# A gated decoder layer on eight cores: four whole fp32 panels are split into high and low parts

## The chip, the cores and the metric

One Trainium2 chip, all 8 cores. Each core computes 64 of the 512 token rows from its own copy of the weights; nothing is exchanged between cores. The time is that of the slowest core, in microseconds (us) on the device. Engines: TensorE (PE; PEld is its weight load), VectorE (DVE), ScalarE (ACT), GpSimd (POOL) and SyncE (SP, which issues the loads).

## The reference

One decoder layer, sequence 512, width 1024, all in fp32. Cut to what matters:

```
proj = rmsnorm(x) @ w_in -> b_a, c_a, h_a (512 each), q, k, v (512 each), qi, ki, wi, qm (512), gate_logits (3 x 1024)
y_a = (b_a * causal_dwconv3(c_a * h_a)) @ w_a_out
y_b = dsa_attention(q, k, v, qi, ki, wi) @ w_b_out        # top 128 of 512 keys by an index score, 8 heads, softmax
y_m = cross_attention(rmsnorm(qm), mem @ w_mem_kv) @ w_m_out   # 256 memory tokens: km, vm
merged = sigmoid(ga) * y_a + sigmoid(gy) * y_b + sigmoid(gm) * y_m
x = x + merged @ w_o
x = x + (silu(gate) * val) @ w_down,  [gate, val] = causal_dwconv3(rmsnorm(x) @ w_up)
```

## The kernel before

The weights stream in as 76 panels, nearly all of 1 MB (128 partitions x 2048 numbers). A panel holds 4 k-tiles of 512 columns of a weight matrix (or 8 of 256), so one product with 512 columns and 1024 rows takes two panels. A core multiplies its own 64 rows and 4 rows before them (68 in all) with most panels; with k, v, km and vm it multiplies all tokens.

There are two ways to multiply a panel.

In parts: ScalarE rounds the panel to float32r (`whi`, line 877, two pieces of 1024 columns), VectorE subtracts it from the panel (`wlo`, line 1082, two pieces, each waiting for the high piece), and TensorE does three matmuls for each k-tile: high x high, high x low, low x high (lines 1224 to 1226, called by `own_rows`). There are four buffers for the parts; a new panel's high part waits until TensorE has used the panel four places earlier among the split ones (`wait_used`).

Whole: TensorE multiplies the panel where it lies as fp32 (`own_rows_whole`, line 1264; the profile shows each such matmul as two instructions, so 8 for a panel). `whole(panel)` says which panels are so. Before the change these are the even up panels, the down panels, and of the input projection ("gy", 0), ("gy", 1), ("c", 0), ("c", 1).

`plan()` writes one list of steps, and every engine walks it in order, doing its own share of each step. An engine's queue is thus this list. For each panel p in turn, `plan` first adds the split of the panel three places on (N_SPLIT - 1) and then the products of panel p. Into this it weaves: "topk" rounds (16, VectorE, two scans of 512 scores each), "features" of the memory (high on ScalarE, low on VectorE), "squares" and "chain norm" (the row norms of qm, km; the norm writes `qn` on VectorE, and the "turn" after it is TensorE's transposes of `qn`), "score", "exp", "normalise", "turn" and "av" of the 8 heads and of the two memory units (`prob`, `far`: VectorE reads the score bank at line 1151). After the "h" product VectorE multiplies it into `c_tok` (line 955), which TensorE turns ("turn", ("u",)). After "av" 7 VectorE makes `yb_lo` (line 1159), for which TensorE waits before the next "av".

The order of the steps before, from the last value product on (lo: with its low part behind it):

```
v 3 | topk 4 | qm 0 | features 5, 6 | topk 5 | split km 0 + lo | qm 1 | features 7, 8 | topk 6 | squares qm |
split km 1 + lo | gy 0 | topk 7 | split vm 0 + lo | gy 1 | chain norm qm | topk 8 | split vm 1 + lo |
km(0) | turn qm | topk 9, 10 | squares km 0 | km(1) | topk 11 | chain norm km 0 | topk 12 | squares km 1 | split h 0 + lo |
vm(0) | topk 13 | turn km 0 | chain norm km 1 | topk 14 | vm(1) | topk 15 | turn km 1 | score 0, 1 | split h 1 + lo |
c 0 | exp 0, 1 | split b 0 + lo | c 1 | normalise 0, 1 | score 2, 3 | split b 1 + lo | h 0 ...
```

The raw panels lie in 10 slots, given by `place`. The load of a panel (SyncE's queue, in order) waits until the panel before it in its slot is done with: for a split one until its low part is made, for a whole one until TensorE has used it.

Of the kernel before, what the change touches and what calls it, by code (L numbers as in the profile page):

```python
# [66 lines left out]

def whole(panel):

    return panel[0] == "up" and panel[1] % 2 == 0 or panel[0] == "down" or panel in (("gy", 0), ("gy", 1), ("c", 0), ("c", 1))  # L70


def plan():

    panels = [(kind, i) for kind in ("k", "qi", "q", "v", "qm", "gy", "km", "vm", "c", "h", "b") for i in range(2)]
    panels += [("gy", 2), ("gy", 3)] + [(kind, i) for kind in ("ga", "gm") for i in range(4)]
    panels += [(kind, i) for i in range(2) for kind in ("wa", "wy", "wm")] + [("wo", i) for i in range(4)]
    for j in range(FT // 2):
        panels += [("up", 2 * j), ("up", 2 * j + 1)] + [("down", j - LAG)] * (j >= LAG)
    panels += [("down", d) for d in range(FT // 2 - LAG, len(DOWN))]  # L80

    at_unit = {("vm", 1): (0, 1), ("c", 1): (2, 3), ("h", 1): (4, 5), ("b", 1): (6, 7), ("gy", 2): (8,), ("gy", 3): (9,)}
    steps, agenda = [], []

    def add(*s):
        steps.extend(s)

    def later(products, *s):

        agenda.extend([products, x] for x in s)  # L90

    def product(*s):
        add(s)
        for entry in agenda:
            entry[0] -= 1
        for entry in [e for e in agenda if e[0] <= 0]:
            add(entry[1])
            agenda.remove(entry)

    def chain(key):  # L100
        if key == ("k", 0, 0):
            later(1, ("squares", key))
        else:
            add(("squares", key))
        if key != ("k", 1, TB // 2 - 1):
            later(2, ("chain norm", key))
        later(7 if key == ("k", 1, TB // 2 - 1) else 5 if key[0] == "k" else 4, ("turn", key))

    indexer = [("idx", h) for h in range(IH)]
    rounds = [("topk", r) for r in range(TOPK // 8)]  # L110
    add(("consts",), ("features", 0), ("split first", 0), ("split first", 1), ("features", 1))
    add(*(("split first", q) for q in range(2, 4)), ("features", 2), ("split", 1), ("split low", 1),
        ("features", 3))
    for p, (kind, i) in enumerate(panels):
        if kind == "k":

            if i == 1:
                continue
            order = [(half, 2 * pair + b) for pair in range(TB // 2) for half in range(2) for b in range(2)]
            for n, (half, b) in enumerate(order):  # L120
                if n == 2:
                    add(("norm", 0), ("norm", 1))
                if n == 4:
                    add(("norm", 2), ("norm", 3), ("split", 2), ("split low", 2))
                if n == 5:
                    add(("features", 4), ("norm", TB))
                if n == 6:
                    add(("factors",), ("split", 3), ("split low", 3))
                product("product", ("k", half, b // 2), b % 2)
                if b % 2 == 1:  # L130
                    chain(("k", half, b // 2))
            add(("split", N_SPLIT), ("split low", N_SPLIT))
            continue
        if (kind, i) == ("wo", 3):
            add(("turn", ("x2", 0)))
        if (kind, i) == ("up", 1):
            add(("turn", ("x2", 1)))
        if (kind, i) == ("qi", 0):
            add(("gate scale",))
        late = low_last if (kind, i) == ("up", 1) else []  # L140
        low_last = []
        add(*late)
        if p + N_SPLIT - 1 < len(panels) and not whole(panels[p + N_SPLIT - 1]):
            add(("split", p + N_SPLIT - 1))
            low_last = [("split low", p + N_SPLIT - 1)]
            if (kind, i) == ("up", 0):
                low_last = [steps.pop()] + low_last
            elif (kind, i) == ("q", 0):
                behind_turns, low_last = [steps.pop()] + low_last, []
            elif (kind, i) not in (("wm", 0), ("wm", 1), ("wo", 0), ("wo", 1), ("wo", 2)):  # L150
                add(*low_last)
                low_last = []
        if kind in ("v", "km", "vm"):

            for t in range(TB if kind == "v" else MB) if i == 1 else ():
                if (kind, t) == ("v", 1):
                    add(("norm", TB + 1), ("norm", TB + 2))
                for part in range(2):
                    product("product", (kind, t), part)
                    for _ in range(2 if kind == "v" and t < 2 else 1):  # L160
                        add(*(indexer or rounds)[:1])
                        del (indexer or rounds)[:1]
                if kind == "km":
                    chain(("km", t))
        elif kind == "qi":
            product("product", ("qi",), i)
            if i == 0:
                later(1, ("key factors",))
            else:
                product("product", ("ki",), 0)  # L170
                add(("index keys",), ("causal",), ("chain norm", ("k", 1, TB // 2 - 1)), ("index keys low",))
                later(1, ("turn", ("qi", 0)), ("turn", ("qi", 1)))
                behind_turns = []
        elif kind in ("q", "qm", "c", "h", "b"):
            product("product", (kind,), i)
            if kind == "q":
                add(*behind_turns)
                behind_turns = []
            if kind == "q" and i == 1:
                add(indexer.pop(0))  # L180
            elif kind == "qm":
                add(("features", 5 + 2 * i), ("features", 6 + 2 * i), rounds.pop(0))
            if kind in ("q", "qm") and i == 1:
                chain((kind,))
            if (kind, i) == ("h", 1):
                later(1, ("turn", ("u",)))
                later(6, ("short conv",))
            if (kind, i) == ("b", 1):
                later(5, ("turn", ("b",)), ("short conv low",))
        elif kind[0] == "g":  # L190
            product("product", (kind, i // 2), i % 2)
            if kind == "gy" and i < 2:
                add(rounds.pop(0))
        elif kind in ("wa", "wm", "wy"):
            product("product", (kind, i), 0)
            if kind == "wm":
                later(1, ("turn", ("mg", i)))
            add(*low_last)
        elif kind == "wo":
            product("product", ("wo", i % 2), i // 2)  # L200
            add(*low_last)
        elif kind == "up":
            product("product", ("up", i // 2), i % 2)
            if i == 1:
                add(("sum of squares",))
            if i == 2:
                add(("row factors",))
            if i % 2 == 1:
                j = i // 2
                if j > 0:  # L210
                    add(("silu", j - 1))
                later(1, ("up back", j))
                if j < FT // 2 - 1:
                    later(3, ("hidden", j))
                    later(4)
                else:
                    later(1, ("silu", j))
                    later(2, ("hidden", j))
        else:
            product("down", i)  # L220
        if (kind, i) in at_unit:
            units = at_unit[kind, i]
            add(*(("score", u) for u in units))
            later(1, *(("exp", u) for u in units))
            later(2, *(("normalise", u) for u in units))
            later(4, *(("turn", ("p", u)) for u in units))
            later(5, *(("av", u) for u in units))
    assert not rounds and not agenda
    return panels, steps
# [26 lines left out]
def hybrid_layer(nc, x, x_features, x_rows, row_features, row_pos, mem, mem_features, columns, panel_weights, out):  # L256
# [4 lines left out]
    panel_at = {p: n for n, p in enumerate(panels)}  # L261
    N_DOWN = len(DOWN)
    split_panels = [p for p in range(len(panels)) if not whole(panels[p])]
    split_at = {p: n for n, p in enumerate(split_panels)}

# [1359 lines left out]
```

How the kernel before makes its waits and increments, by code:

```python
        def wait_used(eng, p):  # L501
            key = completed[panels[p]]
            if key is True:
                eng.wait_ge(panel_used, silent.index(panels[p]) + 1)
            elif key[0] == "rows turned":
                eng.wait_ge(turn_ready, turn_of[key[1]] + 1)
            else:
                eng.wait_ge(bank_ready, use_of[key] + 1)
# [8 lines left out]
        def wait_piece(eng, p, piece):  # L518
            who = piece_engine[2 * p + piece]
            eng.wait_ge(lo_done[who], count(piece_engine, who, 2 * p + piece))
# [1 line left out]
        def wait_bank_read(eng, n):  # L523
            who = last_reader[n]
            eng.wait_ge(bank_read[who], count(last_reader, who, n))
# [1 line left out]
        def wait_turn_read(eng, n):  # L528
            who = turn_reader[n]
            eng.wait_ge(turn_read[who], count(turn_reader, who, n))
# [47 lines left out]
            def load_panel(p):  # L578
                k, n = source[p].shape[1:]
                if there_before[p] is not None and whole(panels[there_before[p]]):
                    wait_used(sp, there_before[p])
                elif there_before[p] is not None:
                    for who in ("dve", "pool"):
                        sp.wait_ge(lo_done[who], count(piece_engine, who, 2 * there_before[p] + 1))
                elif place[p] == N_RAW:
                    sp.wait_ge(bank_ready, use_of["v", TB - 1] + 1)
                elif place[p] == N_RAW + 1:
                    sp.wait_ge(s_ready, IH + LAST_S + 1)
                elif place[p] == N_RAW + 4:
                    sp.wait_ge(merged_done, 4)
```

## Time and profile before

| | us |
|---|---|
| median of 2 runs | 300.32 (299.89 to 300.75) |
| the profiled execution, its own time | 299.93 |
| its span on the slowest core (core 5) | 298.1 |
| spans of the cores | 294.9 to 298.1 |
| busy: TensorE, VectorE, ScalarE | 277.7 (93%), 234.4 (79%), 168.9 (57%) |
| data loaded | 85.26 MB, mean 286 GB/s |

All numbers of a trace are from one execution, on its slowest core. "Busy" of TensorE is modelled, as its matmuls are pipelined; where one matmul follows the other without a gap, the distance of two starts is the better measure. The granted clock of TensorE was 1.00 (full, 2.4 GHz) in all the stages used here.

### The profile page before, as it was taken

Reading aid. Unit: us, or ns where it says so; the run is one execution under the profiler, and the core shown is the slowest. Engines: PE = TensorE matmul, PEld = TensorE weight load, DVE = VectorE, ACT = ScalarE, POOL = GpSimd, SP = SyncE. Lnnn points to the kernel's source line nnn. Section 1 sums busy time; section 2 is a strip of 40 time slices with the busy share of each in tenths; the row PEclk is TensorE's granted clock in tenths of the full one; section 3 lists DMA queues with packets and bytes.
Section 4 is the critical chain, followed back from the end, with each engine's and each line's share of the span. In section 5 each row is a group of like instructions: output and inputs, shape, how many; then the busy total and the mean of one; then the engine's idle time right before and its main releaser. Section 6 shows DMA issues by size and latency. Waiting matters only on the chain.

```text
span 298.1 us, 4849 instructions; the slowest of 8 cores (294.9 to 298.1 us)
## 1 busy us (share of the span) xinstructions
PE 277.7 (93%) x1790; PEld 202.7 (68%) x1790; DVE 234.4 (79%) x452; ACT 168.9 (57%) x285; POOL 30.8 (10%) x37
## 2 busy tenths in 40 slices
PE   0579999999999999999999999988999999999995
PEld 0469985778745886355665665654999997788832
DVE  3465789997699999997998889997477889766354
ACT  3567996984295154786894987851464435321011
POOL 2001667051004040000000000000000000000000
PEclk9999999999999999999999999999999999999999
DMA  6999979994048950999999999999989999999941
GB/s 150 304 324 320 258 285 342 296 345 167 4 160 318 306 200 29 356 319 328 332 345 334 352 351 345 351 340 346 329 301 336 321 334 340 345 344 343 349 157 35
DMA packets 13350, 85.26 MB, mean 286 GB/s; under 512 B 1548, under 2 KB 1804, under 8 KB 3984
## 3 DMA queue, kind: packets, MB, share of 16 engines
q1 hardware_dynamic: 12840, 83.83, 83.9%
q0 software_dynamic: 272, 1.05, 1.2%
q8 instruction: 14, 0.23, 0.3%
q10 hardware_dynamic: 216, 0.09, 0.1%
q14 instruction: 8, 0.07, 0.1%
HBM read 84.70 MB, written 0.26 MB: 285 GB/s over the span
## 4 chain that ended last, share of the span: by engine, by line
PE 65%; DVE 21%; DMA 4%; ACT 4%; issue 3%; SPq 1%; DVEq 0%; ACTq 0%
DVE wlo L1082 12%; PE bank L1224 12%; PE bank L1226 12%; PE bank L1225 12%; PE bank L1271 7%; PE bank L1572 6%; PE bank L1264 5%; DMA raw<-panel 4%; ACT whi L877 2%; PE bank L1243 2%; PE bank L1293 2%; PE bank L1297 2%; PE bank L1298 2%; PE bank L1496 1%; DVE prob L1069 1%
## 5 line engine op out<-in xcount | busy, mean ns | idle before, releaser
L1082 DVE TENSOR_TENSOR wlo<-raw,whi 128x1024 fp32r<-128x1024 f32 (+1 forms) x96 | 110.8, 1200 | 13.9 <-ACT whi L877 12.9
L877 ACT ACTIVATE whi<-raw 128x1024 fp32r<-128x1024 f32 (+1 forms) x96 | 94.4, 1035 | 4.9 <-PE bank L1226 3.1
L1271 PE MATMUL bank<-x_t,raw 128*128 128x66 f32 x352 | 55.1, 251 | 1.8 <-DVE xo_lo L1009 1.5
L1271 PEld LDWEIGHTS bank<-x_t,raw 128*128 128x128 f32 x352 | 51.9, 190 | 2.7 <-issue 2.5
L1224 PE MATMUL bank<-whi,xn_hi 128*128 128x256 f32 (+1 forms) x96 | 31.6, 329 | 13.2 <-DVE wlo L1073 11.1
L1224 PE MATMUL bank<-whi,xo_hi 128*68 128x512 f32 (+2 forms) x96 | 35.1, 369 | 0.0
L1226 PE MATMUL bank<-wlo,xo_hi 128*68 128x512 f32 (+2 forms) x96 | 33.9, 357 | 0.0
L1225 PE MATMUL bank<-whi,xo_lo 128*68 128x512 f32 (+2 forms) x96 | 33.9, 357 | 0.0
L1225 PE MATMUL bank<-whi,xn_lo 128*128 128x256 f32 (+1 forms) x96 | 31.1, 324 | 0.0
L1226 PE MATMUL bank<-wlo,xn_hi 128*128 128x256 f32 (+1 forms) x96 | 31.1, 324 | 0.0
L1224 PEld LDWEIGHTS bank<-whi,xn_hi 128*128 128x128 f32 x96 | 18.6, 194 | 15.1 <-issue 10.0
L688 POOL TENSOR_TENSOR c_stats<-c_stats,m_half 128x8 f32<-128x8 f32 (+3 forms) x8 | 17.8, 2223 | 53.5 <-DVE c_stats L945 53.5
L1293 PE MATMUL bank<-whi,xo_hi 128*66 128x256 f32 x72 | 22.5, 313 | 0.0
L1297 PE MATMUL bank<-whi,xo_lo 128*66 128x256 f32 x72 | 22.5, 312 | 0.0
L770 ACT ACTIVATE u_tok<-bank 66x256 f32<-66x256 f32 x11 | 4.2, 380 | 30.2 <-PE bank L1298 26.3
L1298 PE MATMUL bank<-wlo,xo_hi 128*66 128x256 f32 x72 | 20.2, 281 | 0.0
L1225 PEld LDWEIGHTS bank<-whi,xn_lo 128*128 128x128 f32 x96 | 18.7, 194 | 1.5
L1226 PEld LDWEIGHTS bank<-wlo,xn_hi 128*128 128x128 f32 x96 | 18.6, 194 | 1.4
L1224 PEld LDWEIGHTS bank<-whi,xo_hi 128*68 128x68 f32 (+1 forms) x96 | 13.3, 138 | 8.1 <-issue 1.6
L1226 PEld LDWEIGHTS bank<-wlo,xo_hi 128*68 128x68 f32 (+1 forms) x96 | 13.2, 138 | 6.6
L1572 PE MATMUL bank<-raw,hid 128*64 128x512 f32 x76 | 17.6, 600 | 0.0
L1225 PEld LDWEIGHTS bank<-whi,xo_lo 128*68 128x68 f32 (+1 forms) x96 | 13.3, 139 | 5.6
(208 smaller groups left out, 480.1 us busy)
## 6 DMA issues: line engine op xcount, KB each, us to landing
raw<-panel SPq DMA_DIRECT2D x71, 1024.0 KB, 10.4
raw<-panel SPq DMA_DIRECT2D x4, 512.0 KB, 11.7
x_tok<-x SPq DMA_DIRECT2D x4, 512.0 KB, 17.5
raw<-panel SPq DMA_DIRECT2D x2, 592.0 KB, 22.1
x_feat<-x_features SPq DMA_DIRECT2D x1, 1024.0 KB, 15.4
mem_feat<-mem_features SPq DMA_DIRECT2D x1, 1024.0 KB, 9.1
mem_tok<-mem POOLq DMA_DIRECT2D x1, 1024.0 KB, 14.4
x_feat<-x_features SPq DMA_DIRECT2D x2, 256.0 KB, 5.5
```

Source lines behind the costliest of these rows:

```text
L688: pool.tensor_tensor(st[:, 16:16 + n], st[:, 8:8 + n], m_half[0:rows, 0:n], ALU.pow).then_inc(c_pow, 1)
L877: act.activation(whi[split_at[p] % N_SPLIT][:, sl], raw[place[p]][:, sl], ACT.Copy)\
L1082: dve.tensor_tensor(wlo[at][:, sl], raw[place[p]][:, sl], whi[at][:, sl], ALU.subtract)\
L1224: pe.matmul(o, a[0], b[0], start=start, stop=False)
L1225: pe.matmul(o, a[1], b[0], start=False, stop=False)
L1226: return pe.matmul(o, a[0], b[1], start=False, stop=stop)
L1264: last = pe.matmul(ps[0:R, :], xo[:, 4 * part + k, :], w[:, k, :], start=(part, k) == (0, 0), stop=(part, k) == (1, 3))
L1271: return pe.matmul(ps[:, c * UPR:(c + 1) * UPR], w[:, k, c * P:(c + 1) * P], x2_t[:, k, :], start=start, stop=stop)
L1293: pe.matmul(tb[0:UPR, 0:COLS], x2_hi[:, k, :], w[0][:, k, :], start=k == 0, stop=False)
L1297: pe.matmul(tb[0:UPR, 0:COLS], x2_lo[:, k, :], w[0][:, k, :], start=False, stop=False)
L1298: last = pe.matmul(tb[0:UPR, 0:COLS], x2_hi[:, k, :], w[1][:, k, :], start=False, stop=k == KD - 1)
L1572: last = pe.matmul(s_bank[half][c * OWN:(c + 1) * OWN, :], hid[:, k0 + c, :], w[:, c, at], start=d == 0, stop=d == (N_DOWN - 2, LATE_DOWN[ ...
```

## The change

Two places in `plan()`. `whole()` no longer names gy 0, gy 1, c 0 and c 1, so that these four panels are split like their neighbours and multiplied by `own_rows`. And for the kinds v, km and vm, when the second panel's turn comes, the split step just added (high and low) is taken off the list and put back behind all products of that kind. That concerns gy 0 (now behind the v products), c 0 (behind km) and h 0 (behind vm; it was ahead of vm before). gy 1 and c 1 get their splits from the next panel's turn, directly behind.

```diff
@@ whole
-    return panel[0] == "up" and panel[1] % 2 == 0 or panel[0] == "down" or panel in (("gy", 0), ("gy", 1), ("c", 0), ("c", 1))
+    return panel[0] == "up" and panel[1] % 2 == 0 or panel[0] == "down"
@@ plan
         if kind in ("v", "km", "vm"):
 
+            behind = []
+            if i == 1:
+                behind = [steps.pop() for _ in range(2)]
             for t in range(TB if kind == "v" else MB) if i == 1 else ():
                 if (kind, t) == ("v", 1):
                     add(("norm", TB + 1), ("norm", TB + 2))
@@
                 if kind == "km":
                     chain(("km", t))
+            add(*reversed(behind))
```

The order of the steps that follows from it:

```
v 3 | topk 4 | split gy 0 + lo | split gy 1 + lo | qm 0 | features 5, 6 | topk 5 | split km 0 + lo | qm 1 | ... as before ... |
km(1) | topk 11 | chain norm km 0 | topk 12 | squares km 1 | split c 0 + lo | split c 1 + lo |
vm(0) | topk 13 | turn km 0 | chain norm km 1 | topk 14 | vm(1) | topk 15 | turn km 1 | split h 0 + lo | score 0, 1 | split h 1 + lo |
c 0 ... as before
```

With four more split panels the buffers of the parts are given on in another turn: km 0's parts wait for qm 0 to be used (before: for the first v panel), km 1's for qm 1, vm 0's for gy 0, vm 1's for gy 1, c's for km. The slots of the raw panels change too: vm 1 comes where gy 0 was, c 0 where gy 1 was, c 1 where km 0 was, h 0 where km 1 was, and so on; from ("up", 0) on a panel follows the same panel in its slot as before.

## Rows read from the trace of the kernel before

**Rows 1.** The page, chain of waits: share of the span by engine.

```profile
PE 65%; DVE 21%; DMA 4%; ACT 4%; issue 3%; SPq 1%; DVEq 0%; ACTq 0%
```

**Rows 2.** Stages: length, busy of each engine (instructions), granted clock, DMA share, GB/s.

```profile
93.00:110.00 17.00, 17.00 (x77) 13.60 (x77) 16.46 (x30) 6.23 (x8) 2.76 (x5) 1.00 0.88 287
...
118.00:140.00 22.00, 22.00 (x110) 10.88 (x108) 19.38 (x33) 16.62 (x29) 0.00 (x0) 1.00 0.97 325
140.00:160.00 20.00, 20.00 (x141) 12.36 (x140) 19.21 (x34) 17.37 (x32) 0.00 (x0) 1.00 1.01 336
160.00:180.00 20.00, 18.85 (x103) 12.07 (x98) 16.40 (x19) 14.73 (x20) 0.00 (x0) 1.00 1.01 349
```

**Rows 3.** The chain piece by piece, the whole fp32 products: start, us, what.

```profile
86.12 6.87 PE bank L1264 x16
...
117.64 7.01 PE bank L1264 x16
```

**Rows 4.** Timeline, TensorE: start, us, line, out<-in, count [idle before, releaser].

```profile
80.41 0.40 PE L1224 MATMUL bank<-whi,xo_hi 128*68 128x512 f32 x1
...
85.96 7.03 PE L1264 MATMUL bank<-raw,xo 128*68 128x512 f32 x16
...
98.45 0.41 PE L1243 MATMUL bank<-ident,qn 68*128 68x68 f32 x4
...
116.04 0.60 PE L1243 MATMUL bank<-ident,qn 128*128 128x128 f32 x4
...
124.59 1.08 PE L1496 MATMUL bank<-kT,qT 64*68 64x512 f32 x4
...
136.31 0.47 PE L1243 MATMUL bank<-ident,c_tok 68*128 68x68 f32 x4
...
144.51 1.08 PE L1490 MATMUL bank<-kmT,qmT 128*68 128x256 f32 x4
...
164.50 1.08 PE L1509 MATMUL bank<-prob_t,vm 128*128 128x68 f32 x8 [1.15 <-DVE yb_lo L1159]
```

**Rows 5.** Timeline, VectorE.

```profile
78.53 0.67 DVE L1132 MATCH_REPLACE8 work<-m,work 68x512 f32<-68x512 f32 x1
...
81.80 1.67 DVE L1033 SCALAR_TENSOR_TENSOR memn_lo<-mem_feat,cst,memn_hi 128x256 fp32r<-128x256 f32 x4 [2.59 <-ACT memn_hi L846]
...
91.05 2.35 DVE L1082 TENSOR_TENSOR wlo<-raw,whi 128x1024 fp32r<-128x1024 f32 x2
...
93.32 0.68 DVE L1131 MAX8 m<-work 68x8 f32<-68x512 f32 x1
...
97.11 0.68 DVE L1099 TENSOR_TENSOR qn<-bank,c_stats 68x512 f32<-68x512 f32 x1
...
113.53 0.69 DVE L1099 TENSOR_TENSOR qn<-bank,c_stats 128x512 f32<-128x512 f32 x1
...
119.63 0.68 DVE L1151 CUSTOM_DVE_ANT_0 prob<-far,bank 68x512 f32<-68x512 f32 x1 [0.19 <-DVE e_stats L1151]
...
132.46 0.74 DVE L955 SCALAR_TENSOR_TENSOR c_tok<-bank,n_stats,c_tok 68x512 f32<-68x512 f32 x1
...
139.66 2.36 DVE L1082 TENSOR_TENSOR wlo<-raw,whi 128x1024 fp32r<-128x1024 f32 x2 [1.22 <-ACT whi L877]
...
143.12 0.68 DVE L1151 CUSTOM_DVE_ANT_0 prob<-far,bank 68x512 f32<-68x512 f32 x1
...
163.93 0.43 DVE L1159 TENSOR_TENSOR yb_lo<-bank,yb_hi 128x272 fp32r<-128x272 f32 x1
```

**Rows 6.** Timeline, ScalarE.

```profile
80.61 0.69 ACT L732 ACTIVATE v<-bank,n_stats 128x512 f32<-128x512 f32 x1 [4.92 <-PE bank L1226]
81.19 1.70 ACT L846 ACTIVATE memn_hi<-mem_feat,cst 128x256 fp32r<-128x256 f32 x4
82.79 1.99 ACT L877 ACTIVATE whi<-raw 128x1024 fp32r<-128x1024 f32 x2
```

**Rows 7.** Stage in which the loads pause; columns as in rows 2.

```profile
215.00:220.00 5.00, 5.00 (x52) 5.00 (x51) 3.86 (x8) 2.50 (x4) 0.55 (x1) 1.00 0.71 257
```

## The prediction, made before the changed kernel was run

> **What bounds the kernel now.** I read the chain of waits first: 65% of it is TensorE and 21% VectorE [rows 1], so both set the end, in different stretches. The stage table comes next [rows 2]. In the three stages shown between 93 and 160 us TensorE is busy all the time, and VectorE nearly so: 16.46 of 17, 19.38 of 22, 19.21 of 20. A stretch in which two engines are both full has no engine that can take work for nothing. So the question is how far VectorE runs ahead of TensorE at the places where the two meet, and the two timelines tell that [rows 4, 5]. All four panels that change are handled between 79 and 128 us, inside that stretch.
>
> **The gain, on TensorE.** A plain fp32 product of one kind (two panels) takes 6.87 us for gy and 7.01 us for c [rows 3]. The same product in parts is 24 matmuls: the ones of qm start at 80.41 and the next product begins at 85.96, so 5.55 us [rows 4]. Saved: 1.3 + 1.4 = 2.7 us. Against this row I hold the Trainium skill, "TensorE: Matmul & The Clock Gate", section "Back-to-back issue gap": a lone 512-column matmul takes about 216 ns of array time, by which 24 would take 5.2 us and the gain over both kinds would be an estimated 3.4 us. The trace differs, with 231 ns each (5.55 over 24), and I go by it.
>
> **The cost, on the other two engines.** Each new panel needs its high part on ScalarE and its low part on VectorE. A low part is two instructions; back to back they take 2.27 us (91.05 until the next instruction at 93.32) [rows 5]. Four panels make 9.1 us on VectorE. The high parts take 1.99 us each [rows 6]; ScalarE has room: busy 6.23 of 17 and 16.62 of 22 us [rows 2].
>
> **Where gy's parts fall.** They stand after the last v product and the fifth top-k round. VectorE ends that round at 79.20 (78.53 + 0.67) and then idles until 81.80 [rows 5]. That idle time looks like room, but it isn't: the high parts stand on ScalarE behind the copy of the last v product, which runs from 80.61, and the next instruction starts at 81.19 [rows 6]. So the first high piece ends at about 82.2, and VectorE starts its first new low piece at 82.3 instead of the memory features at 81.80: 0.5 us later, with 4.54 us of new work, so everything behind it is 5.0 us late. What queues there is the memory features' low parts, the top-k rounds, the low parts of km and vm, and the norm of qm. TensorE finds the parts of gy in time (low parts ready by 86.9, gy starts at 85.96 and its second panel at 88.8) and is 1.3 us ahead after gy. But it needs km's second low part (now done at 93.3) and it turns qm at 98.45 [rows 4], while VectorE ends the norm of qm at 97.79 (97.11 + 0.68) [rows 5]. That lead is 0.66 us. With VectorE 5.0 us late the norm ends at 102.8. TensorE thus loses its 1.3 us and stands 4.3 us late, its waits here being some 5.6 us: about half before km's second part, half at the turn.
>
> **Where c's parts fall.** They stand behind the memory key products, ahead of the 14th top-k round, and h's first part moves from there to behind the last top-k round. Up to the last round VectorE has one panel more (7.3 us late), from the first attention score on two more (9.6 us late). The norm of the second km ends at 114.2 now (113.53 + 0.69) and TensorE turns it at 116.04: 1.8 us of lead. It goes to 121.5 against TensorE's 120.3: TensorE 5.5 us late, and after c's gain 4.1 us. Next, scores 2 and 3 wait until VectorE has read scores 0 and 1: 120.31 now (119.63 + 0.68) against TensorE's 124.59, 4.3 us of lead against a delay of 9.6: TensorE some 5 us late. Then comes the turn of u, which needs h's row times c: VectorE ends it at 133.2 now (132.46 + 0.74), TensorE turns at 136.31. The 3.1 us of lead are gone too: TensorE 6.5 us late. VectorE's one real pause there, 1.22 us ahead of 139.66, was a wait for ScalarE [rows 5]; with ScalarE's high part then ready it is filled, and VectorE is 9.6 - 1.2 = 8.4 us late from here. At 144.51 TensorE needs the score that VectorE reads from 143.12 (to 143.80): 0.7 us of lead, so 7.7 us late. At 164.50 it waits for yb's low part already now (1.15 us) [rows 4], which VectorE ends at 164.36 [rows 5]: here TensorE has no lead at all and takes over the whole delay, **8.4 us**.
>
> **After 164 us** TensorE is the bound again (18.85 of 20 us, the missing 1.15 being that wait) [rows 2] and has no slack to give back. The low parts behind are then paced by the buffers that TensorE frees, so they move with it.
>
> **The panel loads.** The slots of the four panels now come free when the low parts are made instead of when TensorE is done, and the loads behind are shifted by the same 5 to 9.6 us as VectorE. For the loads from the 25th panel on the order of who follows whom is the old one or an equal one. From 215 to 220 the DMA share is 0.71 with 1.00 of TensorE's clock [rows 7]: the queue runs empty once there and starts anew on slots that TensorE frees, so a backlog of before that doesn't reach the end. Cost: 0, with a bound of 3 us (what 1 MB takes at the 325 to 349 GB/s of the stages [rows 2]) if one panel came late where it is needed. The sum adds nothing for it, nor is there a gain to be had, since no wait of TensorE here is one for a load.
>
> **Sum.** 0.5 + 4 x 2.27 - 1.22 = 8.4 us; the 2.7 us saved on TensorE lie in its waits and don't shorten the end. The profiled execution took 299.93 us for a span of 298.1; with 8.4 us more: 308.3 us. The median of the two runs shown, 300.32, is 0.4 us above the profiled one; I stay with the latter. The bounds of the terms: no pause filled (9.6 us), or VectorE's idle 2.6 us before 81.80 used after all and the 0.5 us gone (5.3 us).
>
> **Rivals.**
> *The gain wins (faster).* If VectorE's lead hid all the new parts, TensorE's 2.7 us would remain: 297.2 us. For it: the parts are made up to four panels ahead of their use, and gy's are in time for it. Against it: the lead that counts is not that of the parts but that of the norms and score reads queued behind them. It is decided at the turn of qm: the norm would have to end by 97.2, so it could stand no delay whatever. 5%.
> *Less delay.* If the parts of gy started in the idle time at 79.20, that is before the copy of v, 3.1 us go back: 305.2 us. ScalarE's queue order in the code speaks against it. Some pause of VectorE that I take for fixed could also close. 12%.
> *The clock falls.* TensorE now waits some 3 us twice between 91 and 103 us. The granted clock is 1.00 throughout the stages, also in the one with the 1.15 us wait [rows 2, 4]; none of them has a wait this long. If it fell to the lower of its two levels, a product as long as km's (5.55 us for 24 matmuls [rows 4]) would take twice that; most of it would vanish in the later waits, but if it fell for the following vm products as well, TensorE would be 5 us behind VectorE: between 309 and 314 us, say 311.5. 8%. The Trainium skill, "TensorE: Matmul & The Clock Gate", section "HAM oscillation — how this bites in real kernels", says that matmul bursts split by long enough waits fall back to the half rate each time, and names the loss as time on top of the waits; by that rule this rival would be the likely one. No wait in this stretch of the trace of before tests it.
> *Loads bind.* One late panel: 3 us more, 311 us. The empty stretch at 215 speaks against it. 4%.
> *The sum as worked out:* 71%.
> That the products don't change at all is excluded, since the product branches on the same test as the plan.
>
> **How the numbers follow.** A measurement of this kernel can tell about 2% from no change, 6 us. The likeliest case gives 308.3 with about 1.5 us to each side. The range has to take in less delay (305.2) and the cheaper half of the clock rival: 304.5 to 311.5. Above 306.3 lie nearly all of the likeliest case, the clock and the loads: 0.80. Faster by over 2% means under 294.3, for which no rival has a mechanism; I leave 0.03 for what I don't see. The rest, 0.17, is within 2%: less delay, the gain case, and the low edge of the likeliest one.
>
> **What would show it.** In the profile after: VectorE without a pause from about 82 to 165 us; waits of TensorE for VectorE's low part of km, for qn (the norm), for score reads and for the turn of u, some 12 us in all; the c and gy products at 5.5 us instead of 6.9; yb's low part 8 to 9 us later than 164.36, and from there on the same distances as before. Wrong it would be if TensorE turned qm near 97, if VectorE had a pause of over 1 us before 165, or if the stretch from yb's low part to the end became shorter or longer than now by more than 1 us.

## The result: 309.54 us after, 300.32 us before

The changed kernel takes 309.54 us (309.06 to 310.02, two runs) against 300.32 us (299.89 to 300.75): ratio 1.0319, 95% interval 1.0282 to 1.0356, so slower. The prediction was 308.3 us with a range of 304.5 to 311.5. The profiled execution took 309.06 us, its span on the slowest core (core 2) was 307.3 us; the spans of the cores are 303.9 to 307.3. The intervals and ratios, here and below, leave out executions in which the cores of one die ran longer at a lower clock than the others; a median is of all runs where nothing else is said.

The page of the kernel after, chain of waits by engine, to hold against [rows 1]:

```profile
DVE 39%; PE 35%; DMA 12%; issue 4%; ACT 3%; SPq 3%; POOL 1%; DVEq 0%; ACTq 0%
```

TensorE had 65% of the chain and VectorE 21%; now VectorE has the larger part. The waits of TensorE between 79 and 175 us on core 2 (what waited, for what: us in total, times, longest):

```profile
PE bank L1228 <- DVE wlo L1086: 3.0, 1, 3.0
PE bank L1247 <- DVE qn L1103: 2.5, 1, 2.5
PE bank L1513 <- DVE yb_lo L1163: 1.7, 1, 1.7
PE bank L1494 <- DVE e_stats L1155: 0.9, 1, 0.9
PE bank L1247 <- DVE c_tok L959: 0.8, 1, 0.8
PE bank L1500 <- DVE e_stats L1155: 0.8, 2, 0.6
```

In the same stretch before, the only wait was the one for yb's low part, 1.2 us. Timeline of VectorE, core 2, to hold against [rows 5] (start, us, line, out<-in, count, [idle before, releaser]; line numbers of the new kernel are 4 higher, and those of the experiments further down 4 to 8 higher):

```profile
83.41 4.63 DVE L1086 TENSOR_TENSOR wlo<-raw,whi 128x1024 fp32r<-128x1024 f32 x4 [3.14 <-ACT whi L881]
87.96 1.67 DVE L1037 SCALAR_TENSOR_TENSOR memn_lo<-mem_feat,cst,memn_hi 128x256 fp32r<-128x256 f32 x4
...
103.26 0.68 DVE L1103 TENSOR_TENSOR qn<-bank,c_stats 68x512 f32<-68x512 f32 x1
...
115.91 4.62 DVE L1086 TENSOR_TENSOR wlo<-raw,whi 128x1024 fp32r<-128x1024 f32 x4
...
121.95 0.69 DVE L1103 TENSOR_TENSOR qn<-bank,c_stats 128x512 f32<-128x512 f32 x1
...
130.27 0.68 DVE L1155 CUSTOM_DVE_ANT_0 prob<-far,bank 68x512 f32<-68x512 f32 x1 [0.18 <-DVE e_stats L1155]
...
143.10 0.74 DVE L959 SCALAR_TENSOR_TENSOR c_tok<-bank,n_stats,c_tok 68x512 f32<-68x512 f32 x1
...
173.10 0.43 DVE L1163 TENSOR_TENSOR yb_lo<-bank,yb_hi 128x272 fp32r<-128x272 f32 x1
```

And of ScalarE, the answer to [rows 6]:

```profile
81.67 0.69 ACT L736 ACTIVATE v<-bank,n_stats 128x512 f32<-128x512 f32 x1 [4.92 <-PE bank L1230]
82.26 3.89 ACT L881 ACTIVATE whi<-raw 128x1024 fp32r<-128x1024 f32 x4
86.05 1.70 ACT L850 ACTIVATE memn_hi<-mem_feat,cst 128x256 fp32r<-128x256 f32 x4
```

The two executions did not start alike: the last copy of v stands at 80.61 in the one before and at 81.67 here. In every engine's order of steps that point lies ahead of all that the change touches, and it differs by up to some 5 us between the cores of one run, so all distances below are taken **from the last copy of v on the same core**. Read so, the rows give:

| from the last copy of v to | before | after | later by | forecast |
|---|---|---|---|---|
| memory features' low part | 1.19 | 6.29 | 5.10 | 5.0 |
| norm of qm | 16.50 | 21.59 | 5.09 | 5.0 |
| norm of the second km | 32.92 | 40.28 | 7.36 | 7.3 |
| read of score 1 | 39.02 | 48.60 | 9.58 | 9.6 |
| c_tok | 51.85 | 61.43 | 9.58 | 9.6 |
| yb's low part | 83.32 | 91.43 | 8.11 | 8.4 |

The last distance, from the last copy of v to yb's low part, is "the stretch" from here on. It is 83.32 us before and 91.45 after, within 0.03 us, on all 16 cores of the two traces that either kernel has. Timeline of TensorE, core 2, for [rows 4]:

```profile
87.02 0.39 PE L1228 MATMUL bank<-whi,xo_hi 128*68 128x512 f32 x1
...
92.54 0.40 PE L1228 MATMUL bank<-whi,memn_hi 128*128 128x512 f32 x1
...
98.47 0.50 PE L1228 MATMUL bank<-whi,memn_hi 128*128 128x512 f32 x1 [2.97 <-DVE wlo L1086]
...
104.08 0.63 PE L1247 MATMUL bank<-ident,qn 68*128 68x68 f32 x4 [2.53 <-DVE qn L1103]
...
123.24 0.60 PE L1247 MATMUL bank<-ident,qn 128*128 128x128 f32 x4
...
124.78 0.45 PE L1228 MATMUL bank<-whi,xo_hi 128*68 128x512 f32 x1
...
131.11 1.08 PE L1500 MATMUL bank<-kT,qT 64*68 64x512 f32 x4 [0.59 <-DVE e_stats L1155]
...
143.98 0.44 PE L1247 MATMUL bank<-ident,c_tok 68*128 68x68 f32 x4 [0.83 <-DVE c_tok L959]
...
153.18 1.08 PE L1494 MATMUL bank<-kmT,qmT 128*68 128x256 f32 x4 [0.95 <-DVE e_stats L1155]
...
173.69 1.08 PE L1513 MATMUL bank<-prob_t,vm 128*128 128x68 f32 x8 [1.67 <-DVE yb_lo L1163]
```

gy takes 5.52 us (87.02 to 92.54) instead of 6.87 [rows 3], and the 24 matmuls of c stand from 124.78 to 130.52, where the next wait begins: 5.7 us instead of 7.0. The gain of gy goes at once: TensorE stands 4.57 us late at the turn of qm (22.41 from the copy of v, 17.84 before), 6.14 at the turn of the second km, 6.61 at that of u, 7.61 at the memory scores, 8.13 at yb. Two stages of the kernel after, core 2, columns as in [rows 2]:

```profile
98.00:104.00 6.00, 3.08 (x12) 2.18 (x12) 5.93 (x9) 0.07 (x1) 2.63 (x2) 1.00 0.46 168
104.00:110.00 6.00, 5.92 (x22) 4.82 (x23) 5.83 (x11) 1.07 (x2) 0.00 (x0) 0.72 0.55 205
```

Two things are to be seen. TensorE is busy for half of the first stage, VectorE for 5.93 of 6. And after the two waits the granted clock falls to half, the lower of its two levels (1.2 GHz), for some 3 us (the mean is 0.72 in the second stage), which no stage of before shows. All eight cores have such a fall here: five of them behind the second wait, as core 2, and three (0, 3 and 4) already behind the first.

### The profile page after: what moved, and what is told of

It is laid out like the page before. It is cut to its first block, busy times and chain, and to the rows that moved or that the text cites. A ratio compares the mean times of both kernels' runs of the same rounds, so it can differ in the third digit from the quotient of the medians.

```text
span 307.3 us, 4903 instructions; the slowest of 8 cores (303.9 to 307.3 us)
## 1 busy us (share of the span) xinstructions
PE 279.4 (91%) x1806; PEld 208.2 (68%) x1806; DVE 243.4 (79%) x460; ACT 177.0 (58%) x293; POOL 29.5 (10%) x37
## 4 chain that ended last, share of the span: by engine, by line
DVE 39%; PE 35%; DMA 12%; issue 4%; ACT 3%; SPq 3%; POOL 1%; DVEq 0%; ACTq 0%
DVE wlo L1086 21%; DMA x<-x_rows 8%; PE bank L1275 7%; PE bank L1576 6%; PE bank L1230 5%; PE bank L1228 5%; PE bank L1229 5%; DMA raw<-panel 4%; DVE work L1136 2%; ACT whi L881 2%; DVE m L1135 2%; DVE prob L1155 2%; PE bank L1297 2%; PE bank L1301 2%; PE bank L1302 2%
## 5 line engine op out<-in xcount | busy, mean ns | idle before, releaser
L1086 DVE TENSOR_TENSOR wlo<-raw,whi 128x1024 fp32r<-128x1024 f32 (+1 forms) x104 | 120.0, 1202 | 16.1 <-ACT whi L881 15.0
L881 ACT ACTIVATE whi<-raw 128x1024 fp32r<-128x1024 f32 (+1 forms) x104 | 102.1, 1035 | 7.4 <-DMA raw<-panel 3.9
L1228 PE MATMUL bank<-whi,xo_hi 128*68 128x512 f32 (+2 forms) x112 | 41.4, 373 | 0.0
L1230 PE MATMUL bank<-wlo,xo_hi 128*68 128x512 f32 (+2 forms) x112 | 40.2, 362 | 0.0
L1229 PE MATMUL bank<-whi,xo_lo 128*68 128x512 f32 (+2 forms) x112 | 40.2, 362 | 0.0
L1228 PEld LDWEIGHTS bank<-whi,xn_hi 128*128 128x128 f32 x96 | 19.7, 205 | 13.0 <-issue 9.9
L1228 PEld LDWEIGHTS bank<-whi,xo_hi 128*68 128x68 f32 (+1 forms) x112 | 15.5, 138 | 10.3 <-issue 3.2
L692 POOL TENSOR_TENSOR c_stats<-c_stats,m_half 128x8 f32<-128x8 f32 (+3 forms) x8 | 15.8, 1969 | 59.5 <-DVE c_stats L949 59.5
L1230 PEld LDWEIGHTS bank<-wlo,xo_hi 128*68 128x68 f32 (+1 forms) x112 | 15.4, 138 | 8.1
L1229 PEld LDWEIGHTS bank<-whi,xo_lo 128*68 128x68 f32 (+1 forms) x112 | 15.5, 139 | 7.0
```

Source lines behind the costliest of these rows:

```text
L692: pool.tensor_tensor(st[:, 16:16 + n], st[:, 8:8 + n], m_half[0:rows, 0:n], ALU.pow).then_inc(c_pow, 1)
L881: act.activation(whi[split_at[p] % N_SPLIT][:, sl], raw[place[p]][:, sl], ACT.Copy)\
L1086: dve.tensor_tensor(wlo[at][:, sl], raw[place[p]][:, sl], whi[at][:, sl], ALU.subtract)\
L1228: pe.matmul(o, a[0], b[0], start=start, stop=False)
L1229: pe.matmul(o, a[1], b[0], start=False, stop=False)
L1230: return pe.matmul(o, a[0], b[1], start=False, stop=stop)
```

## The experiments

Two mechanisms had to be told apart. **V**: the end is set by VectorE's queue, which got four low parts more; TensorE's speed doesn't matter. **T**: the loss comes with TensorE's new waits and the fallen clock. The 12 runs were made on four chips, each beside the kernel before.

### The first four: halves, short low parts, gy twice

The chip of these four granted less than the full clock in busy stretches; the kernel before took 308.72 us there (14 runs). Their ratios stand for that chip alone. The changed kernel itself was not run there, so no total of these four can be held against its total, and I read the stretch instead.

`e1_gy_whole` and `e2_c_whole` each put one pair back to whole:

```diff
-    return panel[0] == "up" and panel[1] % 2 == 0 or panel[0] == "down"
+    return ... or panel in (("gy", 0), ("gy", 1))        # e1; in e2: ("c", 0), ("c", 1)
-            if i == 1:
+            if i == 1 and steps[-1][0] == "split low":
```

> The changed kernel with gy 0 and gy 1 multiplied whole again; c 0 and c 1 stay in parts, c 0 and h 0 split behind the memory products. Theory V (VectorE's queue sets the delay): two new low parts at 2.27 us, less the one pause of 1.22 us that they can fill, no later start at 82 us: 3.3 us slower than before, about 303.6 us; TensorE waits for no part of km and turns qm as before. Rival G (the gain on TensorE counts besides): 1.4 us less, 302.2 us. Rival C (the fall of the granted clock after the 3 us waits makes a good part of the 9 us): the waits that go before it are gone here, so well under 3 us slower.

> The changed kernel with c 0 and c 1 multiplied whole again; gy stays in parts. Theory V: start 0.5 us later, 4.54 us of low parts, less the pause of 1.22 us: 3.8 us slower than before, about 304.1 us; the two waits of TensorE around km (3.0 and 2.5 us) stay. With the other half the two add up to 7.1 us and not to 8.1, since the pause can be filled only once in the whole change. Rival G: 1.3 us less, 302.8 us. Rival C: the clock falls here as in the changed kernel, so over 5 us slower.

Measured: e1 311.17 us, ratio 1.0064 (1.0010 to 1.0117), stretch 89.16 to 89.20. e2 314.72 us, 1.0204 (1.0161 to 1.0247), stretch 91.43 to 92.03. Both edits did more than meant. The second line tests whether the last step is a split, and with a whole panel ahead the last step is that of an earlier panel: in e1 the split of qm's second panel went behind the v products, in e2 that of vm's behind the km products. Neither tells what half of the change costs. They are repeated below as f2 and f3.

`e3_short_low` makes the low parts of the four panels for 16 of 1024 columns only (the rest of the low buffer keeps an older panel's values, so the products of gy and c are not the reference's):

```diff
                             dve.wait_ge(hi_done, hi_upto(p, piece))
+                            if panels[p] in (("gy", 0), ("gy", 1), ("c", 0), ("c", 1)):
+                                sl = slice(sl.start, sl.start + 16)
```

> The changed kernel in which the low parts of gy 0, gy 1, c 0 and c 1 cover only 16 of the 1024 columns of each piece (the rest of these low parts is left out, old numbers stand there); the high parts, the products in parts, the loads and the order stay. Theory V: VectorE loses only the 0.5 us of the later start and 8 instructions of about 0.1 us, less the pause: 0 to 0.5 us slower than before, 300.3 to 300.8 us; no wait of 2 to 3 us around km. Rival G: faster than before by up to 2.7 us, 297.6 us. Rival S (the delay comes from the high parts on ScalarE, from the buffers of the parts or from the panel slots): still over 305 us.

311.31 us, 1.0077 (1.0045 to 1.0109), stretch 87.46 to 89.36. Taking nearly all of the 9.1 us of low parts away gives back only 2 to 4 us. Some other thing comes next; g1 and h1 name it.

`e4_gy_twice` multiplies both panels of gy a second time (gy's sum is then twice too large), 5.5 us more for TensorE:

```diff
+                        again = key == ("gy", 0)
+                        if again:
+                            own_rows(ps, slice(0, 512), x, p, start=part == 0, stop=False)
```

> The changed kernel with the matmuls of gy 0 and gy 1 done twice into the same sum (the y gate's first half is thus doubled before its tanh): TensorE has 24 matmuls, 5.55 us, more right ahead of its two waits of 3.0 and 2.5 us. Theory V: they fill these waits, the time stays at that of the changed kernel, 309.5 us; if the fall of the clock near 100 us cost something, it is 0.5 to 1 us less. Rival G (TensorE's work counts in full): 5.5 us more, 315 us.

Stretch 91.43 to 91.49 on the eight cores, what it is without the extra products on the other chips. (The time is 314.69 us, 1.0213, 1.0179 to 1.0247. Whether the total too is that of the changed kernel can't be told, as that was not run on this chip.) Waits of TensorE on core 0, from 79 to 175 us as above:

```profile
PE bank L1516 <- DVE yb_lo L1163: 1.7, 1, 1.7
PE bank L1503 <- DVE e_stats L1155: 1.0, 2, 0.8
PE bank L1497 <- DVE e_stats L1155: 0.9, 1, 0.9
PE bank L1247 <- DVE c_tok L959: 0.8, 1, 0.8
```

The two waits around km are gone, and with them the fall to half behind them: between gy and yb no core's clock is under 0.81. Yet yb's low part comes where it came, within 0.04 us. **In the whole change TensorE has over 5 us to spare at gy**; a gain of 1.3 us there can't show. This is V, and it rules T out for the stretch. (It says nothing of what lies behind yb.)

### The halves, clean

On another chip, at full clock (the kernel before: 300.69 us, 7 runs). The edit is that of e1 and e2 with this as the second line:

```diff
+            if i == 1 and not whole(panels[p + N_SPLIT - 1]):
```

`f0_before` and `f1_after` are the two kernels unchanged.

> The kernel before, unchanged, for a profile on the chip of these runs. The four runs so far were on a chip that grants TensorE a lower clock in several busy stretches (0.8 and 0.5 of full); this profile tells what that does to the kernel before. Stretch from the last copy of v on ScalarE to yb's low part on VectorE: 83.3 us on every core of the first trace. If TensorE alone is slowed, it gets longer by what the lower clock costs TensorE between 80 and 164 us, 2 to 4 us; on a chip with a full clock it stays 83.3.

> The changed kernel, unchanged, on the same chip as the others. Theory V: the stretch from the last copy of v to yb's low part is 91.4 us on every core whatever the clock, since VectorE's queue alone sets it; in time 2.7 to 3.2% over the kernel before at full clock, and less (about 2%) where a lower clock has already taken TensorE's share of it. Rival C (the fall of the clock after the waits is what costs): the stretch varies from core to core with the clock.

> The changed kernel with gy 0 and gy 1 whole again, c 0 and c 1 in parts, and nothing else moved (the earlier kernel of this kind had also moved a split of qm behind the v products). Theory V: 2 x 2.27 - 1.22 = 3.3 us more in the stretch from the last copy of v to yb's low part: 86.6 us at full clock; the time 1.1% over the kernel before. Rival G (TensorE's gain counts besides): 85.2 us, 0.6%.

> The changed kernel with c 0 and c 1 whole again, gy 0 and gy 1 in parts, and nothing else moved (the earlier kernel of this kind had also moved a split of vm behind the km products). Theory V: 0.5 + 2 x 2.27 - 1.22 = 3.8 us more in the stretch: 87.1 us at full clock; the time 1.3% over the kernel before. Rival G: 85.8 us. Rival C (clock, which falls after the waits at km here as in the whole change): over 88 us.

| | us | ratio (95%) | features' low | last top-k round | read of score 0 | c_tok | stretch |
|---|---|---|---|---|---|---|---|
| f0_before | 299.26 | | 1.19 | 35.02 | 38.14 | 51.85 | 83.32 |
| f1_after | 309.66 | 1.0318 (1.0264 to 1.0372) | 6.29 | 42.40 | 47.74 | 61.44 | 91.45 |
| f2, only c in parts | 304.35 | 1.0132 (1.0085 to 1.0180) | 1.19 | 37.29 | 42.63 | 56.33 | 86.35 |
| f3, only gy in parts | 305.65 (all four runs: 307.27) | 1.0209 (1.0134 to 1.0284) | 6.29 | 37.91 | 44.76 to 47.57 | 58.45 to 61.27 | 88.47 to 91.30 |

(All in us from the last copy of v.) f2 is slower than the kernel before, though by less than 2%; f3's interval lies on both sides of 2%. c alone costs 3.03, near the 3.3 of the sum: two low parts of 2.27, less the pause. Behind c_tok the kernel before takes 31.47 to yb's low part, and f1, f2, f3 and the three at full clock below take 30.02: **the pause is worth 1.46 us**, not 1.22. Of that, 1.31 lies at the pause itself (from 136.08 to 141.94 before, from 146.71 to 151.26 after, for the same two pairs of low parts), the rest in shorter gaps.

gy alone costs 5.15 at the least, a miss, as the sum says 0.5 + 4.54 - 1.22 = 3.8. The 5.10 at the features is as forecast. The last top-k round is only 2.89 later, as h's first low part has moved behind it. But the read of score 0 is 6.62 later, not 5.1. VectorE has a new pause, ahead of that moved low part. f3, core 1, VectorE and then ScalarE:

```profile
122.93 2.36 DVE L1086 TENSOR_TENSOR wlo<-raw,whi 128x1024 fp32r<-128x1024 f32 x2 [1.66 <-ACT whi L881]
```

```profile
120.68 0.69 ACT L736 ACTIVATE vm<-bank,n_stats 128x512 f32<-128x512 f32 x1 [4.79 <-PE bank L1230]
121.27 0.68 ACT L789 ACTIVATE kmT<-bank,cst 128x512 f32<-128x512 f32 x1
121.84 3.89 ACT L881 ACTIVATE whi<-raw 128x1024 fp32r<-128x1024 f32 x4
```

Read it backwards: the low part waits for the high part, that stands on ScalarE behind the copy of the second vm (and one of kmT), and the copy waits for TensorE. So h's first split, moved behind the vm products, ties VectorE to TensorE. In the whole change VectorE comes too late for it to matter (no pause there); in f3 it is early enough to wait, and now TensorE's clock counts. The same row on core 5, and then that core's stage 104 to 110:

```profile
125.31 2.36 DVE L1086 TENSOR_TENSOR wlo<-raw,whi 128x1024 fp32r<-128x1024 f32 x2 [4.48 <-ACT whi L881]
```

```profile
104.00:110.00 6.00, 6.00 (x18) 4.68 (x17) 5.83 (x11) 0.20 (x1) 0.05 (x1) 0.61 0.77 303
```

On this core the clock fell behind the second wait, while TensorE had products to do, and stayed at half for some 6 us (mean 0.61; core 1 shows 1.00 in this stage). On core 1 it fell too, but behind the first wait, at 97 us, and for some 3 us: there most of the slower work only shortened the second wait, from 2.53 to 1.25 us. Core 5's pause is 4.48 us, and its stretch 91.30 instead of 88.47. So T has a part ahead of yb in the half change, where VectorE waits for TensorE, and none there in the whole one.

### What comes next after the low parts

One more chip at full clock (the kernel before: 300.41 us, 7 runs). `g1_short_low` is e3's kernel again. `g2_gy_early` puts the split of gy 0 behind the first half of the last v product instead of behind the whole:

```diff
                     product("product", (kind, t), part)
+                    if (kind, t, part) == ("v", TB - 1, 0):
+                        add(*reversed(behind))
+                        behind = []
```

`g3_low_pool` has GpSimd make the low parts of the four panels:

```diff
+        if panels[p] in (("gy", 0), ("gy", 1), ("c", 0), ("c", 1)):
+            return "pool"
         return "dve"
```

> The kernel with short low parts (16 of 1024 columns per piece for gy 0, gy 1, c 0, c 1; the rest is left out) once more, on a chip with full clock. What the run on the other chip taught: the memory features' low parts still begin 4.9 us after the last copy of v (1.2 before, 6.3 in the change), because their high parts stand on ScalarE behind gy's high parts. So theory V in its plain form (0 to 0.5 us) is not expected to hold. Theory V+S (ScalarE's 3.8 us of gy's high parts are the next in line under VectorE's 5.1): 3.8 + 0.5 - 1.2 = 3.1 us more from the last copy of v to yb's low part, 86.4 us, up to 1.7 more where the clock falls at km; time about 1.2% over the kernel before. Plain V: 83.8 us and no more than 0.2%.

> The changed kernel with the split of gy 0 (high and low) moved one product earlier, ahead of the last v product's second half, so that ScalarE makes it before the last copy of v and VectorE in its idle 3.1 us. gy 1 stays. Theory V: one low part, 2.27 us, leaves VectorE's full stretch: features 4.0 us after the last copy of v, yb's low part at 89.2 us instead of 91.45 on every core; 2.4% over the kernel before. If the idle time could not be used (a wait for the buffer of the parts): 91.4 us.

> The changed kernel with the low parts of gy 0, gy 1, c 0 and c 1 on GpSimd instead of VectorE; all is computed. No row shows such an instruction on GpSimd; if a piece takes up to twice VectorE's 1.2 us, the waits at km cover it. Theory V+S: as with the short low parts, 86.4 us in the stretch and 1.2% over the kernel before. If GpSimd's work slows VectorE's instructions beside it (1.22 us for a low piece now), the stretch is longer by that; if its own pieces take far more than 2.4 us each, TensorE waits for them and not for VectorE. Rival G (TensorE's gain counts once VectorE is free): under 83.3 us, faster than before.

**g1**: 308.47 us, ratio 1.0235 (1.0164 to 1.0306), where 1.2% was expected, a miss; stretch 87.12 on one core, 88.5 to 88.66 on the others, where 86.4 to 88.1 was. The low parts cost next to nothing now, yet most of the loss stays. VectorE on core 5, at gy and ahead of h:

```profile
81.10 0.18 DVE L1088 TENSOR_TENSOR wlo<-raw,whi 128x16 fp32r<-128x16 f32 x1 [3.15 <-ACT whi L881]
...
83.87 0.18 DVE L1088 TENSOR_TENSOR wlo<-raw,whi 128x16 fp32r<-128x16 f32 x1 [0.77 <-ACT whi L881]
84.27 1.69 DVE L1037 SCALAR_TENSOR_TENSOR memn_lo<-mem_feat,cst,memn_hi 128x256 fp32r<-128x256 f32 x4 [0.22 <-ACT memn_hi L850]
...
120.48 2.36 DVE L1088 TENSOR_TENSOR wlo<-raw,whi 128x1024 fp32r<-128x1024 f32 x2 [1.37 <-ACT whi L881]
```

The copy of v is at 79.36 there, so the features come at 4.91 instead of 1.19: 3.72 us late for ScalarE's four high pieces alone (3.89 us, as in ScalarE's row of the changed kernel), which stand ahead of memn_hi. Then the pause ahead of h: 1.37 us on core 5, whose clock stayed full at km, and 2.81 on core 0, whose clock fell. The difference of these two is that of the stretches, 88.65 to 87.12.

**g2**: 308.92 us, 1.0262 (1.0201 to 1.0323), stretch 91.09: 0.36 gained where 2.3 were expected, a miss. VectorE on core 1:

```profile
79.63 2.36 DVE L1089 TENSOR_TENSOR wlo<-raw,whi 128x1024 fp32r<-128x1024 f32 x2 [2.78 <-ACT whi L884]
81.90 0.68 DVE L1138 MAX8 m<-work 68x8 f32<-68x512 f32 x1
```

The idle time was not used but moved: 2.78 of the 3.14 us stand ahead of gy's low part as in the changed kernel (the difference is the 0.36), only that two top-k rounds which used to come ahead of it come behind it now. To use it, the low part would have to stand behind those rounds with its high part ahead of the copy of v; that order was not tried.

**g3**: 314.60 us, 1.0436 (1.0344 to 1.0528), stretch 96.15 where 86.4 was expected, the highest ratio of all. GpSimd and then VectorE, core 0:

```profile
82.06 9.85 POOL L687 TENSOR_TENSOR wlo<-raw,whi 128x1024 fp32r<-128x1024 f32 x4 [14.28 <-ACT whi L883]
```

```profile
85.33 7.26 DVE L1039 SCALAR_TENSOR_TENSOR memn_lo<-mem_feat,cst,memn_hi 128x256 fp32r<-128x256 f32 x4 [6.37 <-ACT memn_hi L852]
...
123.35 0.67 DVE L1138 MATCH_REPLACE8 work<-m,work 68x512 f32<-68x512 f32 x1
124.06 1.56 DVE L1141 SCALAR_TENSOR_TENSOR work<-work,score 68x512 f32<-68x512 f32 x1
125.66 2.77 DVE L1142 SCALAR_TENSOR_TENSOR far<-work,far 68x512 f32<-68x512 f32 x1
```

While GpSimd subtracts, the four memn_lo take 7.26 us instead of 1.67, and the two instructions with two tiles as inputs 1.56 and 2.77 instead of 0.69. MATCH_REPLACE8 beside them keeps its 0.67. What VectorE gave up it lost again.

### High and low parts for nothing

A fourth chip (the kernel before: 300.54 us, 17 runs). `h1_free_parts` adds to g1's edit the same for ScalarE, so both parts of the four panels are made for 16 of 1024 columns (the products of gy and c are then not the reference's):

```diff
                         sl = piece_slice(p, piece)
+                        if panels[p] in (("gy", 0), ("gy", 1), ("c", 0), ("c", 1)):
+                            sl = slice(sl.start, sl.start + 16)
```

> The changed kernel in which the high and the low parts of gy 0, gy 1, c 0 and c 1 cover only 16 of 1024 columns per piece (the rest of these parts is left out, old numbers stand there): the change with its preparation nearly free, TensorE's 2.7 us saved in full. Theory V+S: VectorE still has its own queue of before to go through, some 0.7 us later at gy and 0.4 us at c, less the pause of 1.2 us: yb's low part 83.3 us after the last copy of v, as before (within 0.5 us), no waits of 2 us and more around km and no fall of the clock there, time within 0.5% of the kernel before. Rival G (TensorE's gain comes through once the parts cost nothing): 80.6 to 82 us in the stretch, 0.5 to 0.9% faster than before.

302.00 us, ratio 1.0055 (1.0028 to 1.0083), stretch 83.74 (83.3 expected, within 0.5). With the parts nearly free, the 8.1 us that the change adds to the stretch fall to 0.4. But **the 2.7 us of TensorE are not gained even now**. VectorE on core 0, where the copy of v is at 79.68:

```profile
81.22 1.69 DVE L1039 SCALAR_TENSOR_TENSOR memn_lo<-mem_feat,cst,memn_hi 128x256 fp32r<-128x256 f32 x4 [0.22 <-ACT memn_hi L850]
...
117.43 2.36 DVE L1090 TENSOR_TENSOR wlo<-raw,whi 128x1024 fp32r<-128x1024 f32 x2 [1.36 <-ACT whi L883]
```

The features are 0.35 later (1.54 from the copy), the read of score 0 is 1.89 later (40.03), the difference being the pause ahead of h's moved split, and the filled 1.46 brings it to 0.42. TensorE waits 1.03 us at the turn of qm, 0.9 for a score, 0.3 for u, 1.7 for yb: what it saves, it waits.

## Why the prediction was right, and the step that failed

**What bounds the kernel: held.** VectorE's queue sets the time of yb, as V says. e4 shows it from TensorE's side (5.5 us more work, no delay), h1 from the other (both parts nearly free, 7.7 of 8.1 us gone). But the high parts on ScalarE are not free either, only hidden: in g1, with the low parts short and the high ones whole, the memory features are still 3.72 of the 5.10 us late, and 5.2 of the 8.1 us stay in the stretch on seven cores.

**The gain: held.** 1.35 us for gy and 1.3 for c in their rows, lost in the next waits. The matmuls of gy follow each other at 230 ns (5.52 over 24), near the 231 of the row by which the prediction went. The Trainium skill, "TensorE: Matmul & The Clock Gate", section "Back-to-back issue gap", has about 216 ns for a lone one; the gain estimated from it would be 3.5 us (13.88 less 2 x 5.18), not the 3.4 of the prediction.

**Where gy's parts fall: held.** Idle until 83.41, 3.14 us (forecast 3.1), 5.10 late (5.0), waits of TensorE 2.97 and 2.53 us, together 5.5 (5.6), half here and half there, 4.57 late at the turn (4.3).

**Where c's parts fall: held on VectorE,** 7.36 (7.3), 9.58 (9.6), 9.58. **The pause was mis-sized:** the sum filled 1.22, the changed kernels at full clock show 1.46, so 8.1 instead of 8.4. On TensorE, 5.5 us late was forecast at the turn of the second km, after a wait of 1.2. On core 2 there is no wait there, as the fallen clock had already made TensorE 6.1 late; on cores 0, 3 and 4, whose clock fell earlier, there is one of 0.8 to 0.9, and they are 5.7 late. On core 2 the waits came to 9.7 us, yb's with them, and not to 12. Behind that turn TensorE is at 6.61 (6.5), 7.61 (7.7), 8.13 (8.4).

**After yb: this step failed.** "They move with it", and the distances should have stayed. On most cores they did: from yb's low part to the end of the core's span it is 134.2 us (within 0.1) on all 16 cores of the two traces of before, and on 9 of the 16 after. On the others, 3 of 8 cores in the one trace of the changed kernel and 4 of 8 in the other, it is 135.7 to 135.8. The 1.6 us more are over the 1 us that the prediction named as a sign of being wrong. Stage 172 to 180 us on cores 0 and 5:

```profile
172.00:180.00 8.00, 8.00 (x41) 5.17 (x40) 6.72 (x7) 6.76 (x10) 0.00 (x0) 1.00 0.97 345
```

```profile
172.00:180.00 8.00, 8.00 (x41) 5.35 (x40) 5.54 (x6) 5.70 (x9) 0.00 (x0) 0.79 0.98 320
```

TensorE's wait for yb's low part has grown from 1.15 to 1.67 us, and behind it the granted clock falls to half on some cores and not on others (core 5 here, mean 0.79). TensorE is the bound there, so those cores pay 1.6 us. I had priced that wait as one that stays what it is.

**The total.** Profiled against profiled it is 309.06 - 299.93 = 9.13 us. Of this 8.11 is the stretch, and 1.06 is the later copy of v on the slowest core (81.67 against 80.61), which moves from run to run (80.0 us on the latest core of f0, 82.6 in f1, 80.95 in h1). The slowest core of this trace has no fall behind yb; in the f1 trace it has (core 4). So the forecast of 308.3 is 1.2 below the measured 309.54 for things outside the sum, which itself was 0.3 too high: which core comes last to its start, and whether its clock falls. Part of the closeness is thus luck, two errors of opposite sign. Their shares in the median of the timed runs stay open, as only the profiled ones have a trace. Nor is it shown that the later start is chance. The mean of the eight cores' last copies of v is 78.6 and 78.3 us in the two traces of before, 79.3 and 79.5 in the two of the changed kernel, and 78.7 to 80.5 in the other six changed ones at full clock. The same two things make g1's total: its latest copy of v is at 83.28, and six of its cores have the 1.6 us behind yb.

**The rivals.** *The gain wins* fell with e4 and h1. *The clock falls* came true as an event on all 8 cores at km, and not as a price ahead of yb: the stretch is 91.45 whether the clock was at half for some 3 us or some 6. On cores 5 and 7, with some 6 us at half behind the second wait, TensorE turns the second km 1.7 us later than on core 0, and at the turn of u all eight stand level again. The Trainium skill's rule ("TensorE: Matmul & The Clock Gate", section "HAM oscillation — how this bites in real kernels") is borne out in that waits of 3.0 and 2.5 us bring the half rate. The loss it names on top of the waits shows only where TensorE is the bound: behind yb, and in f3 and g1 ahead of h. *Less delay* wanted gy's parts in the idle time. It did not come about in the changed kernel; g2 tried for half of it and found 0.36. *Loads bind*: no wait of TensorE for a load stands in the list up to 175 us. None after it either: behind 175 us the list of TensorE's waits on core 2 is that of before, 1.5, 0.9 and 0.4 us, all for VectorE. f1 repeats the result on another chip, 1.0318 beside 1.0319.

**What I didn't see.** That ScalarE "has room" was true of its total and not of its place in the queue: its 3.89 us stand ahead of the memory features and are hidden only behind VectorE's 4.63. And that h's moved split ties VectorE to TensorE's vm product. Neither counts in the whole change; both keep the smaller versions tried here from winning. What the moves of the splits do by themselves, with all four panels whole, was not tried, nor whether leaving h's split ahead of vm, as before, would bring a gain with gy alone in parts. Of the kernels run, none is faster than the one before.

## What to carry to other kernels

When two engines are both full, as here, moving work from one to the other costs what the receiver gets, and the giver's gain turns into waits. Follow the receiver's queue to every place where the two meet and compare the lead there with the added delay; that gave each of six distances of the whole change within 0.3 us. It missed in the half change, where the receiver comes early enough to wait for the giver: follow the other engines' queues too. An engine's free share says nothing about what stands behind the new work in its queue, and a split moved behind a product makes the splitter wait for the multiplier.

## What the hardware showed that I had not expected

Behind a wait of TensorE of 1.15 us the clock stayed full on all 16 cores of the two traces of the kernel before. Behind one of 1.63 to 1.71 us at the same place it fell to half on 3 to 6 of 8 cores in each trace of a changed kernel at full clock, differing from core to core and run to run, at 1.6 us each. That the length of this one wait decides it is not shown, as earlier waits differ too.

The first of the four chips held TensorE's clock between its two levels in busy stretches. e4, core 0, in a stage in which TensorE never waits:

```profile
90.00:98.00 8.00, 8.00 (x32) 5.20 (x31) 7.86 (x15) 4.37 (x6) 3.06 (x1) 0.81 0.44 161
```

The kernel before had mean clocks of 0.95 to 0.96 there and took 308.72 us, against 0.999 to 1.000 in f0 and 300.4 to 300.7 us on the three other chips.

GpSimd took 2.46 us for a 128x1024 subtraction (9.85 for four) where VectorE takes 1.14 to 1.22, and VectorE's instructions with two tile inputs took two to four times as long beside it. The Trainium skill, "SBUF — State Buffer", section "🔬 SBUF: two separate sides", calls the port pair that the two share an exclusive lock, held for a whole instruction; the 2.77 us of the one and the unchanged 0.67 of MATCH_REPLACE8 agree with that.
